# A pooling and mLSTM layer on eight cores: first waits moved to their uses, gates behind the first pooling half, result transposes behind the next scores, two weight loads asked for earlier in a head's last step

## The edit

Seven things move; apart from a few small instructions the work is the same.

- **Waits at their uses.** PE starts when the identity, x and the first weight block are there; the window matrices (cb) and hs are waited for at the first pooling tile, wpl at the first group. cb is loaded in two parts with the identity ahead; cf is loaded behind the first x tiles. The norm gain gb no longer comes as a 512 KB broadcast DMA: a 4 KB row is spread by two matmuls against ones, which ACT copies out.
- **Gate weights.** The two DMAs into wg become one into a staging tile wgs, asked for at tile 3; POOL copies it into wg at tile 12.
- **Gates.** All five gates stand at the head of the second pooling half, on PE and ACT.
- **Small group.** The group of tile 0 moves to that of tile 4, in both halves.
- **Result transposes.** y_transpose(c - 1) of a chunk step moves behind the scores, ACT's four copies of it behind the tanh of o; k's transposes move ahead of the sample update. At a head's start the two transposes of the head before move likewise.
- **Ring loads.** The first two of the four loads at the end of step 16 move to its start. In the pooling half the loads move to tiles 7, 9, 11, 13, 15, 16.
- **Merge.** SP asks for the first ypS ahead of the last head's stores.

```diff
     def groups_after(t):
+        return () if t == 0 or t % 4 else (0, 4) if t == 4 else (t,)
...
         def head_chunk(h, c):
             tokens("k", h, c)
             chunk_update(h, c - 1, 2)
+            tokens("v", h, c)
+            k_transpose(h, c)
+            sample_update(h, c, 0)
+            tokens("o", h, c)
+            scores(h, c)
             if c > 1:
                 y_transpose(h, c - 1)
-            tokens("v", h, c)
-            sample_update(h, c, 0)
-            k_transpose(h, c)
-            tokens("o", h, c)
-            scores(h, c)
             sample_update(h, c, 2)
...
         def pool_step(j, t):
+            if j == 0 and t == 0:
+                e.wait_ge(cb_in, 16)
+                e.wait_ge(hs_in, 32)
             pool_tile(j, t)
-            if t % 4 == 0:
-                pool_group(j, t)
+            if j == 0 and t == 4:
+                e.wait_ge(wpl_in, 16)
+            for g in groups_after(t):
+                pool_group(j, g)
...
         def pooling_second():
+            e.wait_ge(pool_wg, 2)
+            for g in GATE_ORDER:
+                gates(g)
...
-        e.wait_ge(cf_in, 16)
-        e.wait_ge(cb_in, 16)
-        e.wait_ge(wgi_in, 16)
-        e.wait_ge(wgf_in, 16)
         e.wait_ge(pool_set, N_SET)
-        e.wait_ge(wpl_in, 16)
-        e.wait_ge(hs_in, 32)
+        gain()
+        e.wait_ge(id_in, 16)
         pooling_first()
...
         # scalar_program, head_chunk
-                y_out_T(h, c - 1)
             copy_out(("v", h, c), vt[c % 2][:, :], func=AF.Copy)
...
             copy_out(("o", h, c), to[:, :], func=AF.Tanh, scale=0.5)
+            if c > 1:
+                y_out_T(h, c - 1)
             copy_out(("z", h, c), zs[:, :], func=AF.Silu)
...
         # gpsimd_program
         def head_chunk(h, c):
+            if c == 16:
+                load(5 * h + 13)
+                load(5 * h + 14)
             e.wait_ge(act_pj, pj_read(("o", h, c)))
...
             if c == 16:
-                for l in range(5 * h + 13, 5 * h + 17):
-                    load(l)
+                load(5 * h + 15)
+                load(5 * h + 16)
...
         # sync_program, after the last state_out
+        yp_load(0)
         head_out(NH - 1)
```

More of the change, by code:

```diff
@@ L23 @@
 POOL_WINDOWS = (2, 4, 8, 16)
-N_SET = 4
+N_SET = 5
 def _pool_mats():
@@ L224, in build @@
     lfR = keep("lfR", [4, NTOK])
+    place_nbR = place[0]
     nbR = keep("nbR", [4, NTOK])
@@ L228, in build @@
     assert place[0] <= 229376, place[0]
+    place[0] = place_nbR
+    ngr = keep("ngr", [1, D])
+    one_r = keep("one_r", [1, 128])
     place[0] = free0
@@ L338, in tp, with groups_after @@
         tp_use[key] = len(tp_use)
+    def groups_after(t):
+        return () if t == 0 or t % 4 else (0, 4) if t == 4 else (t,)
     def pj_pool(j, t):
         pj(("pool", j, t), "D")
-        if t % 4 == 0:
+        for g in groups_after(t):
             for dc in range(4):
-                pj(("zp", j, t, dc), "A", ("zp", j))
-                pj(("mix", j, t, dc), "D")
+                pj(("zp", j, g, dc), "A", ("zp", j))
+                pj(("mix", j, g, dc), "D")
+    GATE_ORDER = (4, 0, 1, 2, 3)
+    for half in range(2):
+        pj(("gb", half), "A")
     for t in range(19):
@@ L355, in build @@
             pj_pool(0, t - 2)
+    for g in GATE_ORDER:
+        pj(("gate", g), "A")
     for t in range(18):
@@ L652, in head_tile_E @@
             tokens("o", h, 0)
+            scores(h, 0)
+            if h > 0:
+                y_transpose(h - 1, 16)
+            tokens("z", h, 0)
             if h > 0:
                 y_transpose(h - 1, 0)
-            scores(h, 0)
-            tokens("z", h, 0)
             mlstm_E(h)
@@ L699, in pool_tile, with gain @@
             ins.then_inc(pe_pj, 1)
+        def gain():
+            e.wait_ge(ngr_in, 16)
+            for half in range(2):
+                e.matmul(out=bank(("gb", half))[:, :], lhsT=one_r[:, :], rhs=ngr[:, 512 * half:512 * half + 512], start=True, stop=True).then_inc(pe_pj, 1)
         def pool_group(j, t):
@@ L973, in pooling_first @@
             square(0)
+            for half in range(2):
+                copy_out(("gb", half), gb[:, 512 * half:512 * half + 512], func=AF.Copy)
             for t in range(19):
@@ L979, in pooling_first @@
                 if 1 <= t <= 17:
-                    if (t - 1) % 4 == 0:
-                        gates((t - 1) // 4 - 1 if t > 1 else 4)
                     pool_a(0, t - 1)
-                if t >= 2 and (t - 2) % 4 == 0:
-                    pool_z(0, t - 2)
+                if t >= 2:
+                    for g in groups_after(t - 2):
+                        pool_z(0, g)
         def pooling_second():
+            for g in GATE_ORDER:
+                gates(g)
             for t in range(18):
@@ L993, in pooling_second @@
                     pool_a(1, t)
-                if t > 0 and (t - 1) % 4 == 0:
-                    pool_z(1, t - 1)
+                if t > 0:
+                    for g in groups_after(t - 1):
+                        pool_z(1, g)
         def merge(j, i, g):
@@ L1523, in sync_program @@
                 rows_out(0, 0)
-            if t >= 2 and (t - 2) % 4 == 0:
-                yp_spill(0, t - 2)
+            if t >= 2:
+                for g in groups_after(t - 2):
+                    yp_spill(0, g)
         rows_out(0, 16)
```

79 lines of the change are left out of this document (44 added, 35 removed).

## The program it belongs to

```python
hn = rmsnorm(x, norm_g)
proj = hn @ w_in          # a, z_pool, q, k, v, o, z_m, i, f, g_pool, g_mlstm
# branch A: trailing means over 2/4/8/16 tokens minus the token
y_pool = (pooled @ w_pool[g]) * pool_scale * silu(z_pool)
# branch B, per head and chunk, with a running maximum m
s = (q @ k.T) * w_intra
num = s @ v + w_inter * (q @ C);  den = sum(s) + w_inter * (q @ n)
C = decay * C + (k * w_state).T @ v          # also n, m
h = num / max(|den|, exp(-m_t))
y_mlstm = sigmoid(o) * headnorm(h) * silu(z_m)
u = sigmoid(g_pool) * (y_pool @ wbp) + sigmoid(g_mlstm) * (y_mlstm @ wbm)
y = rmsnorm(x + u @ w_out, final_g)          # and the new states
```

## The kernel as it stood

| | us |
|---|---|
| runs of the kernel before | 1713.35, 1714.0, 1720.39 (median 1714.0) |
| the profiled execution | 1716.01 |
| its span, on core 4 | 1714.5 (cores 1696.9 to 1714.5) |
| PE busy in the span | 1506.0 (88%) |
| DVE, ACT, POOL busy | 821.7, 703.0, 412.8 |
| TensorE clock granted, mean of core 4 | 0.962 of full speed |

### Its profile

The page is one execution under the profiler, slowest core; times in us unless marked ns, Lnnn a source line. Parts: engine busy times, 40 slices in busy tenths (PEclk is TensorE's granted clock), DMA queues, the critical chain, the costliest instruction groups (busy, mean ns, idle before and its releaser), DMA issues.

```text
span 1714.5 us, 28143 instructions; the slowest of 8 cores (1696.9 to 1714.5 us)
## 1 busy us (share of the span) xinstructions
PE 1506.0 (88%) x8404; PEld 680.4 (40%) x8404; DVE 821.7 (48%) x1459; ACT 703.0 (41%) x1327; POOL 412.8 (24%) x387
## 2 busy tenths in 40 slices
PE   1888799999996999997999997999994899889996
PEld 0444354434442344443344433344341344434443
DVE  0433534665673665563666663655653122123334
ACT  1644324555552555552555553555552111112111
POOL 2211002333341433342333332333332000000001
PEclk9999899999998999997999998999997899999998
DMA  9686044566589654579444569544557532575424
GB/s 165 139 162 104 19 98 99 153 155 159 141 190 162 160 146 145 156 177 181 148 160 149 160 168 185 159 138 140 166 159 162 136 120 77 129 161 170 136 74 159
DMA packets 141290, 247.20 MB, mean 144 GB/s; under 512 B 15338, under 2 KB 54122, under 8 KB 141128
## 3 DMA queue, kind: packets, MB, share of 16 engines
q1 hardware_dynamic: 100156, 205.99, 40.1%
q0 software_dynamic: 40992, 39.41, 16.7%
HBM read 191.39 MB, written 94.11 MB: 167 GB/s over the span
## 4 chain that ended last, share of the span: by engine, by line
PE 64%; DVE 10%; DMA 9%; issue 8%; ACT 4%; POOL 2%; SPq 0%; DVEq 0%; ACTq 0%; POOLq 0%
PE PJ L503 22%; PE PJ L511 8%; PE CU L560 4%; DMA ring<-w_in 3%; PE CU L762 3%; PE CU L511 2%; DVE yln L1147 2%; DVE st L1220 2%; PE SN L762 2%; ACT GR L944 2%; DMA ring<-wbm 2%; PE PJ L762 2%; PE NUM L511 2%; POOL sm L1374 2%; DMA wpl_t<-w_pool 2%
## 5 line engine op out<-in xcount | busy, mean ns | idle before, releaser
L503 PE MATMUL PJ<-ring,hnT 128*128 128x512 bf16 (+1 forms) x2272 | 545.3, 383 | 30.9 <-DMA ring<-w_in 30.9
L503 PEld LDWEIGHTS PJ<-ring,hnT 128*128 128x128 bf16 (+1 forms) x2272 | 213.0, 100 | 279.6 <-issue 67.3
L1137 DVE SCALAR_TENSOR_TENSOR Css<-Css,decb,CU 128x512 f32<-128x512 f32 x256 | 180.0, 745 | 85.6 <-PE CU L560 84.0
L1127 DVE SCALAR_TENSOR_TENSOR Cst<-Cst,decb,CU 128x512 f32<-128x512 f32 x256 | 179.5, 742 | 73.1 <-PE CU L554 71.8
L1369 POOL TENSOR_SCALAR to<-to 128x512 f32<-128x512 f32 x64 | 95.8, 1497 | 473.9 <-ACT to L849 473.9
L907 ACT ACTIVATE Cbf<-Cst,decb 128x512 bf16<-128x512 f32 x256 | 177.1, 716 | 18.2 <-DVE Cst L1125 18.2
L511 PE MATMUL PJ<-hnT,ring 128*128 128x512 bf16 (+1 forms) x736 | 164.8, 379 | 5.4 <-ACT qT L849 4.5
L944 ACT ACTIVATE GR<-zs,sm 128x512 f32<-128x512 f32 x64 | 46.2, 722 | 186.8 <-POOL sm L1374 186.8
L1354 POOL CAST Csb<-Css 128x2048 bf16<-128x2048 f32 x64 | 121.1, 1892 | 0.0
L511 PEld LDWEIGHTS PJ<-hnT,ring 128*128 128x128 bf16 x736 | 70.6, 101 | 94.0 <-issue 18.2
L1372 POOL TENSOR_TENSOR zs<-to,zs 128x512 f32<-128x512 f32 x64 | 81.0, 1266 | 69.1 <-ACT zs L849 69.1
(11 more groups left out here) (258 smaller groups left out, 1982.3 us busy)
## 6 DMA issues: line engine op xcount, KB each, us to landing
Css<-sC SPq DMA_DIRECT2D x64, 1024.0 KB, 9.0
C_s<-Css SPq DMA_DIRECT2D x64, 1024.0 KB, 6.0
ring<-w_in POOLq DMA_DIRECT2D x28, 1024.0 KB, 18.2
yTs<-ysp SPq DMA_DIRECT2D x32, 512.0 KB, 6.1
xt<-xp SPq DMA_DIRECT2D x16, 512.0 KB, 8.8
ysp<-yTb SPq DMA_DIRECT2D x16, 512.0 KB, 2.7
ypS<-ypsp SPq DMA_DIRECT2D x32, 256.0 KB, 4.1
xr<-xp SPq DMA_DIRECT2D x16, 512.0 KB, 5.5
```

Source lines behind the costliest of these rows:

```text
L503: ins = e.matmul(out=b[0:nt(t), :], lhsT=hnT[:, kc, c0:c1], rhs=w[:, kc, :], start=(kc == 0), stop=(kc == 7))
L1127: e.scalar_tensor_tensor(out=cst[:, dc, :], in0=cst[:, dc, :], scalar=decb[:, 4 * c + h:4 * c + h + 1], in1=CU[n % 2][:, :], op0=ALU.mult, ...
L1137: e.scalar_tensor_tensor(out=cst[:, dc, :], in0=cst[:, dc, :], scalar=decb[:, dcol:dcol + 1], in1=CU[n % 2][:, :], op0=ALU.mult, op1=ALU.a ...
```

## Forecast, written ahead of the run

PE, busy 1506 of 1714.5 us, was taken as the bound, so only its stops could be won. 45 + 34 + 13 + 13 = 105 gave 1611 us against the profiled 1716, 1609 against the median; range 1583 to 1645.

## Timing with the edit

Run time went down by 5.8%.

The changed kernel takes 1616.0 us (median of four runs, 1613.9 to 1622.0); the kernel before, run beside it, has 1714.0 (median of three runs, 1713.4 to 1720.4). The ratio is 0.9418, with a 95% interval of 0.9389 to 0.9448, so about 100 us are gone. The profiled execution took 1617.5 us, with a span of 1616.0 on core 6 (cores 1604.3 to 1616.0); PE is busy for 1478.7 us, 92% of it, at a mean granted clock of 0.971.

The account below looks back on a forecast made before the run.

Parts of the forecast that it names:

- Result transposes: Chunk steps of the heads: PE's stops for yln and TP's copies go, 45 us won, ends 36 and 50.
- Ring loads: Passages between heads: loads asked for 11.4 us earlier remove PE's ring waits, 34 us won, ends 12 and 39.
- what stays: Passages between heads: with landings as before, PE's stops ahead of z would be 2.2, then 0.6, then none.
- Merge: Start of the merge: ypS asked for 11 us earlier, yTs becomes the bound; 13 us won, ends 5 and 19.
- The sign that I gave: At the merge: PE waits 4 to 9 us for yTs in place of the wait for ypS.
- Start and pooling: Kernel start and both pooling halves: 16.6 + 2.5 - 6 = 13 us won, ends 5 and 23.
- its first term: Kernel start: PE's first pooling tile comes at 29 us, 16.6 us earlier than 45.60.
- its last: Second pooling half: small group and first zp products now come behind the wait for pooled, about 6 us later.
- The middle term: First pooling half: gates of 8 us leave it, only 2.5 us counted as won because x tiles bound steps.
- No wait came back in the chunk step: Rival, chunk step: DVE's Cst products or ACT's casts stop PE for 0.6 in place of 0.87; 1642 us, chance 0.12.
- The clock did not fall: Rival, heads: denser PE work lowers the granted clock to 0.88; slower, 1741 us, chance 0.04.
- Rival 2: Passages and merge: transfers hidden no better, 12 us won at the passages and 5 at the merge; 1639 us, chance 0.13.

Follow-up runs that it names:

- back_ring_loads: The changed kernel with all four ring loads of a head back at the end of step 16; ratio 0.9577 to the kernel before.
- before_late_loads: The kernel before, with three of the last head's four ring loads issued only after the first yTs has landed; ratio 0.9937 to the kernel before.
- start_waits: The changed kernel with PE's waits for the window matrices, hs and the pooling weights back at its start; ratio 0.9445 to the kernel before.
- late_ring_loads: The changed kernel with three of the last head's four ring loads issued only after the first yTs has landed; ratio 0.9335 to the kernel before.

## Looking back

### Why the prediction came out, step by step

**Result transposes (forecast 45, ends 36 and 50).** Right in mechanism and size. From the first q of its chunks to the next head the four heads are 44.3 us shorter (means of the cores, 964.8 to 920.5); undoing it costs 50.8, of which 2.2 are at the passages. That the sample update would arrive just in time at its bank was right too: 0.3 us earlier it costs 6.1.

**Ring loads (forecast 34, ends 12 and 39).** The mechanism was right, the size somewhat small: the heads' other 38.6 us (means of the cores, 85.3 to 46.7) are at the passages. The step that missed is "what stays": I left stops of 2.2 and 0.6 us, from landings as late as before, and none stayed, since z landed in 16 us where I had put 20.0. The request itself is worth 27.6 of the 38.6. With it undone the passages are still 10.3 shorter than before: there stand the transposes behind z, and landings of 15.9, 14.5 and 15.7 us where the first two were 20.0 and 18.4; what made them faster stays open. The Trainium skill's rule that transfers of all issuing engines run on the same engines (DMA: Bandwidth & Descriptors, section "Issuing engines are not separate DMA queues") holds here without harm: from 481 to 498 us the engines were full (DMA share 1.06, since packet times overlap), but z was the first of the four loads and landed 0.6 us before PE came to it, while the other three, which PE needs later, took 29 to 38 us.

**Merge (forecast 13, ends 5 and 19).** It gained 5.2, and this is the step that failed: "with 2 MB of loads out of the way I expect the small store at about 1321 and yTs 12 us later". It took 17.9 us in place of 11.7. The loads were not out of the way: from 1197 to 1234 four ring loads, the ypS loads and the last stores shared the engines, and ypS now stood ahead of the store. With ypS back behind it the store took 11.1 us, but PE stood for ypS as before; with three ring loads deferred it took 2.7, and the gain that I had put at the upper end came, 20.9 from the kernel before. The sign that I gave, a wait of 4 to 9 us for yTs in place of that for ypS, missed too: PE stood 5.27 for ypS, where I had expected no long stop, and 9.62 for yTs. I had also taken for a gain that two ring loads start earlier there; back_ring_loads shows that it costs 5.4, of which up to 3 can be spread. The Trainium skill's rule from the same section of DMA: Bandwidth & Descriptors, that all transfers run on the same engines, agrees with the runs here (2.7 us for the store against 17.9). I had weighed it at the passages alone, and not for loads that nobody needs yet.

**Start and pooling (forecast 13, ends 5 and 23).** The sum is right, 12.5 as a mean of the cores (7.3 between the two profiled ones, and 8.6 against before_late_loads, which starts as the kernel before does), and so are its first term and nearly its last: the first tile comes 16.2 earlier (16.6 forecast), and the second half grows by 7.1 (6). Of the 16.2, the waits are worth 11.3 (start_waits); the other 4.9 go with the loads' order and the gate weights, which no run takes apart. The middle term, 2.5 for the gates, measures 3.5, in part by luck: with the waits back at the start the first half lasts 94.8 us, 9.8 less than before (6.8 less than in before_late_loads), about what the gates' 8 us and the moved small group would give, and 6.3 was lost again behind an early start. That loss was no term of the sum.

**The rivals.** No wait came back in the chunk step. The clock did not fall in the profiled execution either: the stretch of the second head behind its first step (length, busy us by engine, granted clock, DMA share, GB/s) has PE busy for 221.3 of 227.2 us at 1.00.

```profile
502.00:729.20 227.20, 221.31 (x1220) 98.10 (x1243) 148.32 (x274) 129.58 (x250) 84.68 (x66) 1.00 0.69 175
```

Rival 2 was half right, for the merge. The sum of 105 had about 99.5 behind it: 4 us more in the heads, 8 less in the merge, and 1 lost in the rest. That the first two offset each other in part is luck. The forecast of 1609 is 7 below the median.

### What to carry to other kernels

A load that is asked for earlier helps where its reader is next and harms where it runs beside loads that are needed sooner: before moving one ahead, list what else is in flight until its reader comes, and defer what has slack. An instruction that waits for the latest result of a step belongs behind everything in the step that doesn't, and a short operation put ahead of one that would wait for its bank is worth that wait, here 0.11 us a step. When a wait at the start goes, look at what feeds the next stage: half of an 11 us head start was lost again, most of that behind the x tiles.

### What the hardware showed that I had not expected

By bytes written, a ring load costs the DMA engines about twice or more of what a transfer in SP's queue costs. The rows give packets, MB and the share of the sixteen engines' time for each queue (POOL's is q0, SP's q1); the first two are the changed kernel from 1217 to 1234 us, the third is late_ring_loads from 1205 to 1225:

```profile
q0 software_dynamic: 1443, 1.44, 58.3%
q1 hardware_dynamic: 1435, 2.47, 51.5%
```

```profile
q1 hardware_dynamic: 2593, 5.32, 75.6%
```

For 1 MB that is 0.583 x 17 / 1.44 = 6.9 us of all engines for the ring loads, 3.5 for SP's transfers beside them, and 0.756 x 20 / 5.32 = 2.8 with three of the ring loads away. The two shares of the first stretch add up to 1.10, so packet times overlap and the figures are upper bounds. A ring load reads its block as float32 and writes it as bf16, 2 MB for the 1 MB that the rows count: by bytes read its 6.9 are 3.4, no more than SP's 3.5. Whether the reading, the smaller packets or the cast makes the cost, no run here takes apart. By this measure the three deferred loads are worth at most 21 us of all engines, and the merge gained 15.7; the size of a tile was a poor measure of what its load does to its neighbours. That the small store takes 2.7 us with three ring loads away and 17.9 among them, and that C_p ahead of it in SP's queue slowed from 6.7 to 20.6, fits the Trainium skill, DMA: Bandwidth & Descriptors, section "Queues, rings and completion order", by which each engine takes turns between the queues it has work for.
